# Reordering the prologue of a three-stage transformer kernel: input parts, coefficient angles and the first norm's sum of squares

## The diff under test

The first weight tile is fetched ahead of the input, the later constants behind the fourth weight tile, and the SSM inputs later. ScalarE rounds that weight tile first, makes the high parts of the input ahead of the squares, and computes the magnitudes of the coefficients between them. VectorE does the coefficient angles first, then the low parts, and half of the angle reduction; it adds no squares of this norm. TensorE sums all 8 square tiles over their partitions itself, four of them inside `u` 0 and four inside `u` 1, accumulating in PSUM, and the spread stands behind `u` 1.

```diff
 def square_tile(name, k):
+    if name == "mix0":
+        return work(R, SEQ * k, [P, SEQ])
 # SyncE
-            for i in range(4):
-                sp_eng.dma_start(X[:, 2 * i:2 * i + 2, :], xT[:, 2 * i:2 * i + 2, :]).then_inc(s_x[i], 16)
             for n, (key, K, N, who) in enumerate(weights):
...
-                if n == 1:
+                if n == 0:
+                    for i in range(4):
+                        sp_eng.dma_start(X[:, 2 * i:2 * i + 2, :], xT[:, 2 * i:2 * i + 2, :]).then_inc(s_x[i], 16)
+                if n == RAW_SLOTS:
                     sp_eng.dma_start(CON[:, MATS_N:], consts[:, MATS_N:]).then_inc(s_in, 16)
 # TensorE
+            def input_squares(tiles):
+                for k in tiles:
+                    pe.wait_ge(s_sqk, k + 1)
+                    for b in range(NB):
+                        ins = pe.matmul(psS[:, 0, b:b + 1], square_tile("mix0", k)[:, b * P:(b + 1) * P], ones[:, 0:1],
+                                        start=(k == 0 and b == 0), stop=(k == KD - 1 and b == NB - 1))
+                if tiles[-1] == KD - 1:
+                    ins.then_inc(s_ms, 1)
...
+                    elif key == ("u", 0, 0):
+                        product(key, between={6: range(0, 4)})
+                    elif key == ("u", 0, UNSCALED - 1):
+                        product(key, between={3: range(4, KD)}, reads=True)
+                        spread_root("mix0")
 # ScalarE
-            for i in range(2):
-                act.dma_start(sp[i], ssmp[0][:, 3 * GR + SSM_BC * i:3 * GR + SSM_BC * (i + 1)]).then_inc(s_ssmp[i], 16)
+            def input_parts_and_root():
+                def raw_high(k):
+                    act.wait_ge(s_x[k // 2], 16)
+                    act.activation(Hh[:, k], X[:, k], ACT.Copy, scale=par(late["mix0"], k)).then_inc(s_gh, 1)
+                round_weights(0)
+                raw_high(0)
+                raw_high(1)
+                magnitudes(0)
+                raw_high(2)
+                raw_high(3)
+                round_weights(1)
+                for k in range(4):
+                    square("mix0", k)
+                for k in range(4, KD):
+                    raw_high(k)
+                for k in range(4, KD):
+                    square("mix0", k)
+                do(act.activation(stat[:, 3, 11:12], eps, ACT.Sqrt))
+                round_weights(2)
+                for i in range(2):
+                    at = 3 * GR + SSM_BC * i
+                    act.dma_start(sp[i], ssmp[0][:, at:at + SSM_BC]).then_inc(s_ssmp[i], 16)
+                root("mix0")
+                round_after(first_job["mix0"])
+                act.wait_ge(s_rr, SPREAD["mix0"] + 1)
+                act.activation(rinv, psO[:, :], ACT.Copy).then_inc(s_rs, 1)
...
-                squares_and_root(f"mix{l}")
+                if l:
+                    squares_and_root(f"mix{l}")
+                else:
+                    input_parts_and_root()
                 high_parts(f"mix{l}")
-                if l == 0:
-                    magnitudes(0)
 # VectorE (reduce_angle now takes the stages to do, out of its six)
-            for k in range(KD):
-                add_square("mix0", k)
-                low_raw("mix0", k)
             dve.wait_ge(s_ssm0, 16)
             prepare(0, 0)
+            for k in range(KD):
+                low_raw("mix0", k)
+            reduce_angle(arg, range(0, 3))
...
                 if l == 0:
-                    for part in range(1, 5):
+                    reduce_angle(arg, range(3, 6))
+                    dve.sem_inc(v["args"], 1)
+                    for part in range(2, 5):
                         prepare(0, part)
```

More of the change, by code:

```diff
@@ L920, in product @@
                     if between and k in between:
-                        square_mean(between[k])
+                        if key[0:2] == ("u", 0):
+                            input_squares(between[k])
+                        else:
+                            square_mean(between[k])
                     hi, lo = moving(key, k)
@@ L968, in square_mean @@
             def square_mean(name):
-                pe.wait_ge(s_sqm, (KD - 1) * (NORMS[name] + 1))
+                pe.wait_ge(s_sqm, (KD - 1) * NORMS[name])
                 blocks = MEM // P if name == "mem" else NB
@@ L1418, in square @@
                     act.wait_ge(s_took["dve"], taken[last_product[name] + (k,)][1])
-                if k >= 3:
-                    act.wait_ge(s_sqm, (KD - 1) * NORMS[name] + k - 2)
+                if k >= 3 and name != "mix0":
+                    act.wait_ge(s_sqm, (KD - 1) * (NORMS[name] - 1) + k - 2)
                 src = memf[:, k] if name == "mem" else X[:, k]
-                dest = square_tile(name, k) if k else tmp[:, 2, 0:cols]
+                dest = square_tile(name, k) if k or name == "mix0" else tmp[:, 2, 0:cols]
                 do(act.activation(dest, src, ACT.Square), s_sqk)
@@ L1440, in root @@
                 do(act.activation(root_tok[:, 0, 0:blocks], psS[:, 0, 0:blocks], ACT.Sqrt, bias=eps), s_sd)
+            def input_parts_and_root():
[24 more added lines that the diff above has]
+                act.activation(rinv, psO[:, :], ACT.Copy).then_inc(s_rs, 1)
             def squares_and_root(name):
-                if name != "mix0":
-                    do(act.activation(stat[:, 3, 11:12], eps, ACT.Sqrt))
+                do(act.activation(stat[:, 3, 11:12], eps, ACT.Sqrt))
                 for k in range(KD):
@@ L1452, in squares_and_root @@
                         act.activation(hi[:, k], X[:, k], ACT.Copy, scale=par(late[name], k)).then_inc(s_gh, 1)
-                    if name in last_product and k + 1 < KD:
+                    if k + 1 < KD:
                         round_after(last_product[name] + (k,))
[L1455 to L1461, removed]
+                round_after(last_product[name] + (KD - 1,))
                 if name == "final":
@@ L1955, in residual, with reduce_angle @@
                         low_raw(norm, i)
-            def reduce_angle(a):
+            def reduce_angle(a, stages):
                 big = 1.5 * 2.0 ** 23
[L1960 to L1964, removed]
+                for i in stages:
+                    if i == 0:
+                        ts(red, a, 1.0 / (2 * math.pi), big, ALU.mult, ALU.add)
+                    elif i == 1:
+                        ts(red, red, big, None, ALU.subtract)
+                    elif i < 5:
+                        stt(a, red, -(6.28125, 1.93500518798828125e-3, 3.01991598195675286e-7)[i - 2], a, ALU.mult, ALU.add)
+                    else:
+                        ts(a, a, 3.1415925, -3.1415925, ALU.min, ALU.max)
             def reduce_small(a):
@@ L1991, in coefficient_sine @@
             def coefficient_sine():
-                reduce_angle(arg)
+                reduce_angle(arg, range(6))
                 dve.sem_inc(v["args"], 1)
```

## The program it belongs to

```python
for i in range(DEPTH):
    h = rmsnorm(x, norm_mix[i])
    proj = h @ w_in[i]
    q, k, v, cb, cc, cx, u, g = jnp.split(proj, IN_SPLITS, axis=-1)
    ...
    ys = jax.nn.gelu(s5_ssm(u, ssm_a_re[i], ssm_a_im[i], ssm_b_re[i], ssm_b_im[i],
                            ssm_c_re[i], ssm_c_im[i], ssm_d[i], ssm_log_dt[i]))
    ...
```

## Baseline

| | |
|---|---|
| time, median of 3 runs | 2662.37 us (2657.68 to 2665.24) |
| profiled execution: its time, its span | 2657.64 us, 2655.8 us |
| TensorE matmuls busy over the span | 2482.7 us (93%) |
| TensorE busy, 0 to 20 us / 20 to 40 us / 40 to 60 us | 0.36 / 12.23 / 20.00 us |
| TensorE busy, 60 to 80 us / 80 to 100 us | 19.62 / 13.36 us |
| granted clock in the same five stretches | 1.00 / 0.75 / 1.00 / 1.00 / 0.83 |
| VectorE busy in the same five stretches | 9.75 / 15.65 / 15.22 / 17.09 / 15.98 us |

### Profiler output for the unedited kernel

One profiled execution on the slowest core, in us unless ns is written; L12 is line 12 of the kernel. 1 busy time (PEld: TensorE's weight loads), 2 busy tenths in 40 slices (PEclk: granted clock), 3 DMA queues, 4 the chain that ended last, 5 costly groups with the idle time before them and its releaser, 6 DMA issues. The chain is left out here.

```text
span 2655.8 us, 33872 instructions
## 1 busy us (share of the span) xinstructions
PE 2482.7 (93%) x12515; PEld 1976.4 (74%) x12515; DVE 1276.4 (48%) x2482; ACT 978.2 (37%) x1564; POOL 1257.1 (47%) x1638
## 2 busy tenths in 40 slices
PE   5899889999999999988999999999877997899998
PEld 4678568888888778766888878876554676788887
DVE  6884453353335568445333243357788743512211
ACT  5233342332222432333333232253427854423322
POOL 5443335555556634433555555564323442455453
PEclk9999899999999999989999999999979998999999
DMA  4232122333222323222233222233210011232222
GB/s 142 73 89 73 58 69 80 104 112 103 96 95 88 105 82 88 66 60 64 84 108 119 95 88 97 93 97 112 80 48 1 2 41 32 73 102 96 95 96 87
DMA packets 80291, 218.62 MB, mean 82 GB/s; under 512 B 15744, under 2 KB 25344, under 8 KB 79616
## 3 DMA queue, kind: packets, MB, share of 16 engines
q1 hardware_dynamic: 60912, 200.96, 23.5%
q10 hardware_dynamic: 19216, 15.51, 2.1%
HBM read 207.78 MB, written 2.10 MB: 79 GB/s over the span
## 5 line engine op out<-in xcount | busy, mean ns | idle before, releaser
L866 POOL TENSOR_TENSOR w_lo<-w_raw,w_hi 128x256 fp32r<-128x256 f32 x1494 | 1173.9, 817 | 1255.4 <-ACT w_hi L1403 1255.4
L926 PE MATMUL psG<-h_hi,w_hi 128*128 128x512 f32 x1880 | 756.3, 402 | 25.3 <-POOL w_lo L866 21.2
L927 PE MATMUL psG<-h_lo,w_hi 128*128 128x512 f32 x1880 | 740.4, 394 | 0.0
L928 PE MATMUL psG<-h_hi,w_lo 128*128 128x512 f32 x1880 | 739.5, 393 | 0.0
L1403 ACT ACTIVATE w_hi<-w_raw 128x1024 fp32r<-128x1024 f32 (+4 forms) x417 | 403.9, 969 | 512.7 <-PE psG L928 498.7
L926 PEld LDWEIGHTS psG<-h_hi,w_hi 128*128 128x128 f32 x1880 | 358.9, 191 | 115.9 <-issue 34.1
L928 PEld LDWEIGHTS psG<-h_hi,w_lo 128*128 128x128 f32 x1880 | 357.9, 190 | 76.7
L927 PEld LDWEIGHTS psG<-h_lo,w_hi 128*128 128x128 f32 x1880 | 358.9, 191 | 75.2 <-issue 2.9
L926 PE MATMUL psG<-m_hi,w_hi 128*128 128x512 f32 x800 | 312.5, 391 | 1.1 <-DVE m_lo L1859 1.1
L928 PE MATMUL psG<-m_hi,w_lo 128*128 128x512 f32 x800 | 311.8, 390 | 0.0
L927 PE MATMUL psG<-m_lo,w_hi 128*128 128x512 f32 x800 | 311.7, 390 | 0.0
(11 more groups left out here) (324 smaller groups left out, 2805.2 us busy)
## 6 DMA issues: line engine op xcount, KB each, us to landing
w_raw<-wstream SPq DMA_DIRECT2D x327, 512.0 KB, 3.3
w_raw<-wstream SPq DMA_DIRECT2D x64, 256.0 KB, 2.6
w_raw<-wstream SPq DMA_DIRECT2D x16, 384.0 KB, 3.0
work_b<-work_b ACTq DMA_DIRECT2D x16, 256.0 KB, 3.6
work_b<-cmpw ACTq DMA_DIRECT2D x2, 2048.0 KB, 8.3
x<-xT SPq DMA_DIRECT2D x4, 512.0 KB, 6.4
small_work<-ssmp ACTq DMA_DIRECT2D x8, 256.0 KB, 4.0
outT<-x SPq DMA_DIRECT2D x1, 2048.0 KB, 6.3
```

The costliest lines, as they stand in the source:

```text
L866: ins = pool.tensor_tensor(lo[:, c], w[:, c], hi[:, c].bitcast(F32), ALU.subtract)
L926: pe.matmul(out, whi, hi, start=(k == 0), stop=False)
L927: pe.matmul(out, whi, lo, start=False, stop=False)
L928: ins = pe.matmul(out, wlo, hi, start=False, stop=(k == K - 1))
```

## Forecast, written ahead of the run

TensorE's waits and work in the first 90 us were taken as the bound: a start 0 to 3.5 us earlier against longer products, third product 1 us earlier to 3 us later, about +1 us: 2663 us, range 2655 to 2669.

## On the chip

New time over old: 1.0034, so close to no change.

| | kernel before | changed kernel |
|---|---|---|
| time, median of 12 runs | 2661.69 us (2654.57 to 2665.24) | 2668.82 us (2665.10 to 2676.69) |
| ratio to before, 95% interval | | 1.0034 (1.0023 to 1.0045) |
| profiled execution: its time, its span | 2657.64 us, 2655.8 us | 2667.32 us, 2665.5 us |
| third product (`u` 2) ends | 49.81 us | 56.49 us |

The changed kernel is slower by 0.34%. The ratio is that of the means of the runs (2669.65 and 2660.70 us), 9 us apart; the medians are 7.1 us apart, the two profiled spans 9.7 us. The end of a product is the start of its last matmul plus that matmul's duration.

The account below looks back on a forecast made before the run.

Parts of the forecast that it names:

- the early weight tile: Before the first product: fetching that tile earlier stops mattering, because VectorE's angles precede the first low part, ready at 15 to 19 us.
- The price of the squares: On TensorE, in the way of both products: eight square tiles summed instead of one, 7.8 us in all, 7 us more.
- what the third product loses by following its parts: Third product, no longer hidden behind the second: parts at 1.03 us each instead of 0.68, 2 to 3 us more.
- what lies between the second product's end and the third's start: After the second product: 1 us for the spread plus 3.3 us until the first normalised part is split.
- the delay goes through to the restart of TensorE: TensorE's restart, at 86.64 us before, moves with the fourth product, by about +1 us.
- the halved angle steps: VectorE's remaining angle steps: halving them does not help, as ScalarE's sines wait for its fourth product's take and weight rounding.
- the count of 25 us: First product to third: 7.2 first product, 7.8 squares, 5.5 second product, 1 spread, 3.3 first part; 24.6 us before.
- The term mis-sized in it: The second product on TensorE, counted at 5.5 us, with the squares counted separately.
- the strongest way to a slow result: Single-column matmuls count as idleness, granted clock halves over both products: 48 matmuls at 0.43 instead of 0.23 us, 10 us, 2672 us.
- the 6 that were thought possible: Coefficient angles on VectorE: 9.8 us before, beside GpSimd's splitting; undisturbed they might take 6 us.
- the up to 3.5 us: First product on TensorE: starts at 16 to 19.5 us instead of 19.64, so 0 to 3.5 us earlier.
- the rest of the kernel: Everything after TensorE's restart at the rotation: unchanged, as the change acts on the first 90 us only.

## Review

### Why the prediction was wrong

The prediction was 2663 us, about 1 us over the time of before, with a chance of 0.84 for no difference beyond 0.3% and 0.06 for a slower kernel. The kernel became 0.34% slower (1.0034, interval 1.0023 to 1.0045), 9 us by the means. Its median, 2668.82 us, lies just inside the forecast range of 2655 to 2669 us, but the sum had 1 us where 9 were lost.

**The main cause.** From its first product to the spread TensorE never pauses in the changed kernel, and by the end of the third product 6.7 us of the loss are there (56.49 instead of 49.81 us). The change puts two costs on TensorE: 56 more records of single-column matmuls, with a lower clock around them, and a wait in the open for the normalised input behind the second product. What it removes, a wait of 7.77 us ahead of the spread and about 1 us of slow spread, pays for only one of them. With one square tile summed instead of eight (the other seven left out) the third product ends 9.4 us earlier and the time falls from 1.0034 to 0.9994 of before; with the spread moved back between the first two products, and so all eight tiles summed inside the first, it ends 5.6 us earlier and the time falls to 1.0011; with both, 13.7 us earlier and 0.9987. The early angles on VectorE have a part too: with the low parts of the input ahead of them, and both costs still in place, the first product started 6 us earlier, the third ended 2.9 us earlier, and the time was 1.0002 of before.

**What was right.** That the early weight tile would not matter: it is split by 12.76 us, and the first product starts at 19.75 us instead of 19.64, since VectorE does the angles first. With VectorE's low parts put ahead of the angles the first product started at 13.80 us. The price of the squares was near (7.8 us forecast, 8.31 measured), and so was what the third product loses by following its parts (2 to 3 us forecast; it took 8.33 us instead of 5.60), as was what lies between the second product's end and the third's start (4.3 us forecast for the spread and the first normalised part, 3.9 measured). And the delay goes through to the restart of TensorE at the first rotation: ScalarE's sines start at 63.76 us instead of 57.10, behind the copying of the fourth product out of PSUM, though VectorE has their arguments ready at 60.88 us, and the rotation at 93.26 instead of 86.64 us, so the halved angle steps save nothing. VectorE waits 7.60 us for the sines instead of 4.83.

**The step that failed** is the count of 25 us from the first product's start to the third's, with the third ending at most 3 us later than before. Measured were 28.4 us (19.75 to 48.16), and an end 6.7 us later (56.49 instead of 49.81): 0.1 by the start, 3.8 by this count (24.6 before) and 2.7 in the third product. The term mis-sized in it is the second product: 5.5 us were counted for it without its squares, at the full clock, and it took 8.6 (13.3 us less 4.68). Steps go from 0.23 us a matmul to 0.43 after each stretch of squares, and the second stretch itself took 4.68 us where the first took 3.63: its matmul records start 0.11 us apart up to 36.1 us and 0.21 us apart from 36.3 us on. With one tile summed the second product took 5.6 us (6.55 less 0.95). So the lower clock cost about 4 us by this estimate (8.6 less 5.6, and 4.68 less 3.63); the prediction had it as the strongest way to a slow result, at 10 us over both products, and left it out of the sum.

The granted clock was 0.67 from 30 to 40 us in the changed kernel, with TensorE busy throughout and 32 records of single-column matmuls in the middle, and 0.98 with only eight of them there. It fell to the lower level, 1.2 GHz, while the engine never paused. The Trainium skill, page "TensorE: Matmul & The Clock Gate", section "What's actually happening", says that the low clock is the default state and that activity releases it. The trace agrees for the kernel's first matmuls, at 0.43 us and then 0.23.

Each record of the single-column matmuls (two records stand for one matmul of the program) took 0.115 us at the full clock (32 in 3.68 us, from the first weight load to the next product's), and their weight loads fill that time, as this row of the changed kernel shows (PEld is TensorE loading weights):

```profile
25.05 3.76 PEld L992 LDWEIGHTS psS<-consts,work_m 128*128 128x128 f32 x32
```

So the price of these matmuls is the loading of the square tile. The same page of the Trainium skill, section "LDWEIGHTS (loading the stationary operand)", lets a weight load's time follow from its columns alone, by an estimate from its formula 107 ns for 128 of them. The trace is close to that at the full clock; after the fall in the second stretch a record took 0.21 us.

A smaller miss: the first product's start was put at 16 to 19.5 us and came at 19.75, so none of the up to 3.5 us came that the sum set against its losses. The angles took 9.9 us (8.95 to 18.8), again beside GpSimd's splitting, and not the 6 that were thought possible. With the low parts ahead of them they took 7.8 us (20.79 to 28.6), GpSimd being busy for 3.25 us from 20 to 30 us.

**What the prediction did not see.** It held the rest of the kernel to be unchanged. Behind the rotation another 3 us are lost by 230 us. Most of it is in the first SSM step, behind which the next product starts 9.0 us later than before (132.10 instead of 123.07 us), where the rotation was 6.6 us late: TensorE waits 3.89 us for VectorE instead of 3.00 and then runs twelve groups of small matmuls mostly at the lower clock, in 4.4 us instead of 2.8. The timeline of TensorE in the changed kernel there:

```profile
127.66 0.44 PE L1064 MATMUL psT<-work_b,work_m 128*64 128x128 f32 x4 [3.89 <-DVE work_b L1904]
...
129.19 0.65 PE L1068 MATMUL psT<-work_b 128*64 128x128 f32 x4
...
131.75 0.42 PE L1068 MATMUL psT<-work_b 128*64 128x128 f32 x4
```

Whether this loss belongs to the change or to how the executions happened to lie is not settled. In the one profiled execution of each other kernel, the same part (first rotation to 230 us) loses 2.9 us against before with the sum back on VectorE, 4.2 us with the spread back between the products, nothing with both put back, and 2.0 to 2.7 us in the other three. So it is not the mark of one part of the change.

### What to carry to other kernels

Before work is moved onto the engine that bounds a stage, weigh it against the one wait that it may fill: here either the squares or the later spread could have stood in the old gap of 7.8 us, and both together could not. A reduction by matmuls with one moving column costs a weight load each (here 0.115 us a record), and what follows may run at the lower clock (here 0.43 us a matmul instead of 0.23), so price the neighbours at that clock too. A step that is moved out of an engine's gap must still have independent work behind it: the spread between two products had the second product to hide the normalisation, and behind it nothing.

### What the runs showed of the hardware

A TensorE that the profile shows busy without a pause can still fall to the lower clock: 10.00 us busy of 10, granted clock 0.67, in and after 32 records of single-column matmuls, against 0.98 with 8 of them there. The same happened with eight records where TensorE had waited 1.63 us ahead of them, in the kernel with the sum back on VectorE: the matmuls behind them ran at 0.43 us each, granted clock 0.82 from 30 to 40 us. An earlier start does not carry through one to one either: with the first product 6 us earlier, by VectorE's low parts ahead of the angles, the third ended only 2.9 us earlier, with a granted clock of 0.66 from 20 to 40 us.
